# Moving the first token block's out-projection, residual and squares into the last sixteen attention steps of a hybrid encoder layer

### Which function is being tuned?

```
mod = silu(c) @ w_ada + b_ada ; sh1, sc1, g1, sh2, sc2, g2 = split(mod)
h = rms_norm(x) * (1 + sc1) + sh1
q_a, k_a, v_a, qk_m, v_m, o_m, gates = split(h @ w_in)
y_attn = axial rotary grouped-query attention (8 heads of 64, 2 key/value heads)
y_mem  = bidirectional mLSTM (4 heads of 128, chunks of time)
x = x + g1 * (concat(y_attn, y_mem) @ w_out)
h = rms_norm(x) * (1 + sc2) + sh2
x = x + g2 * ((silu(h @ w_gate) * (h @ w_up)) @ w_down)
out = rms_norm(x)
```

### What does the change do?

- `first_proj` now starts at FP = 495 and runs for 16 steps, two matmuls each: four steps a token tile, so that it covers tiles 0 to 3. It uses PSUM banks 7 and 5, and waits for DVE's reading of the tile before.
- DVE runs `residual1(0)` to `residual1(3)` at steps 499, 503, 507 and 511.
- ScalarE runs `square(5, 0..2)` between exps, ahead of exps 1004, 1012 and 1020; `square(5, 3)` follows the last exp.
- The transposes of attention block 30 move from step 501 to the seam, those of block 31 behind the third step of the FFN; DVE's copies of them follow, and both stores move to the FFN.
- DVE makes all four `norm1` ahead of attention's last output copies.
- SP loads the residual of tiles 2 and 3 first, then `fngb`, then the weights.

```diff
--- before.py
+++ after.py
@@ -684,7 +684,7 @@
                 pool_cf, pool_cb, pe_num, dve_raw = (sem(n) for n in ("pool_cf", "pool_cb", "pe_num", "dve_raw"))
                 dve_fin, pool_hq, pe_yt, dve_y4 = (sem(n) for n in ("dve_fin", "pool_hq", "pe_yt", "dve_y4"))
                 mb_in, g1_in, g2_in, fng_in, x5_in = sem("mb_in"), sem("g1_in"), sem("g2_in"), sem("fng_in"), sems("x5_in", 4)
-                FP = 503
+                FP = 495
                 FBs, FBbs = (ps[7], ps[5]), (psb[7], psb[5])
                 NS, T0, NI = 512, 4, 160
 
@@ -723,9 +723,9 @@
                     return "third", NI + t - 3 * NI - 1
 
                 turn_at = {}
-                for o in range(31):
+                for o in range(30):
                     T = 16 * (o + 1) + 4
-                    while fill_at(T)[0] != "third" or fill_at(T)[1] in third or (T >= FP - 8 and fill_at(T)[1] % 2):
+                    while fill_at(T)[0] != "third" or fill_at(T)[1] in third:
                         T += 1
                     third[fill_at(T)[1]] = ("turn_o", o)
                     turn_at[o] = T
@@ -850,7 +850,7 @@
                     load_kb(1)
                     load_vb(1)
                     for T in range(NS):
-                        for o in range(4 * NH, 31):
+                        for o in range(4 * NH, 30):
                             if T == turn_at[o] + 2:
                                 store_y(o)
                         if T == 48:
@@ -875,15 +875,15 @@
                             sp.wait_ge(y4_out[0], 16 * 7)
                             sp.dma_start(out=mb[:, 4:8, :], in_=mixv[:, 4:8, 0:512]).then_inc(mb_in, 16)
                         if T == 497:
+                            wait_M_left(sp)
+                            for tt in range(2, 4):
+                                load_x5(tt)
                             for i in range(2):
                                 sp.wait_ge(xa_out[i], 16 * 2 * NH)
                             sp.dma_start(out=fngb[:], in_=fng_d).then_inc(fng_in, 16)
                             sp.wait_ge(wcast, 16 * 88)
-                            wait_M_left(sp)
                             for n in range(4):
                                 load_w(n)
-                            for tt in range(2, 4):
-                                load_x5(tt)
                         if T < T0:
                             continue
                         kind, I = fill_at(T)
@@ -1119,14 +1119,17 @@
                         mm.then_inc(pe_half, 1)
 
                     def first_proj(m):
-                        hf_, k = m // 4, 4 + m % 4
+                        tt, hf_, k0 = m // 4, m % 4 // 2, 4 + 2 * (m % 2)
                         if m == 0:
                             pe.wait_ge(mb_in, 16)
                             pe.wait_ge(dve_y4, 16)
-                        if m == 4:
-                            pe.wait_ge(dve_yst, 31)
-                        mm = pe.matmul(ps[7 - 2 * hf_][:, :], mb[:, k, 0:128], wo[:, k, hf_ * 512:(hf_ + 1) * 512], start=(k == 4), stop=(k == 7))
-                        if k == 7:
+                            pe.wait_ge(dve_yst, 30)
+                            pe.wait_ge(dve_half, NU)
+                        if tt and k0 == 4:
+                            pe.wait_ge(dve_r1, 3 * (tt - 1) + hf_ + 1)
+                        for k in range(k0, k0 + 2):
+                            mm = pe.matmul(ps[7 - 2 * hf_][:, :], mb[:, k, tt * 128:(tt + 1) * 128], wo[:, k, hf_ * 512:(hf_ + 1) * 512], start=(k == 4), stop=(k == 7))
+                        if k0 == 6:
                             mm.then_inc(pe_o, 1)
 
                     pe.wait_ge(mask_in, 32)
@@ -1158,7 +1161,7 @@
                                 half_proj(I)
                             elif kind == "third":
                                 third_step(I)
-                        if FP <= T < FP + 8:
+                        if FP <= T < FP + 16:
                             first_proj(T - FP)
 
                 def act_stage2():
@@ -1184,6 +1187,8 @@
                     act.activation(out=EG[:].rearrange("p d c h -> p (d c h)"), in_=ps[5][:, 0:256], func=AF.Exp, scale=-1.0).then_inc(act_gate, 1)
                     act.activation(out=Aa[:], in_=IA[:], func=AF.Exp).then_inc(act_gate, 1)
                     for g in range(2, 2 * NS):
+                        if g in (2 * FP + 14, 2 * FP + 22, 2 * FP + 30):
+                            square(5, (g - 2 * FP - 14) // 8)
                         exp(g)
 
                 def out_copies(o):
@@ -1329,10 +1334,11 @@
                             dve.tensor_tensor(out=hn[:], in0=hf[:], in1=ssh[:].unsqueeze(2).broadcast_to([128, 8, 128]), op=ALU.mult).then_inc(dve_fin, 1)
 
                     for T in range(NS):
-                        if T == NS - 1:
+                        if T == FP + 4:
                             wait_M_left(dve)
-                            residual1(0)
-                        if T % 16 == 15:
+                        if T >= FP + 4 and (T - FP) % 4 == 0:
+                            residual1((T - FP) // 4 - 1)
+                        if T % 16 == 15 and T < NS - 1:
                             out_copies(T // 16)
                         if T == 300:
                             dve_mk_scale(scale2, 32, gffnT, 1)
@@ -1443,6 +1449,7 @@
                         for n in range(max(4, NJ * tb), NJ * (tb + 1)):
                             load_w(n)
                             if n == 8:
+                                store_y(30)
                                 store_y(31)
                         if tb + 1 < NB:
                             load_mix(tb + 1)
@@ -1487,15 +1494,11 @@
                         if ti == 0:
                             pe.wait_ge(mb_in, 16 * (tb + 1))
                         for hf_ in range(2):
-                            if tt >= 4:
-                                bank = 7 - hf_
-                                pe.wait_ge(dve_r1, 3 * (tt - 1) + hf_ + 1)
-                            else:
-                                bank = (7, 5)[hf_] if tt == 2 else (4, 6)[hf_]
-                                if tt >= 2:
-                                    pe.wait_ge(dve_r1, 3 * (tt - 2) + hf_ + 1)
-                                else:
-                                    pe.wait_ge(dve_osb, 63 + hf_)
+                            bank = 7 - hf_
+                            if tt == 4:
+                                pe.wait_ge(dve_osb, 64)
+                                pe.wait_ge(dve_yst, 32)
+                            pe.wait_ge(dve_r1, 3 * (tt - 1) + hf_ + 1)
                             k0 = 4 if tb < NH else 0
                             for k in range(k0, 8):
                                 mm = pe.matmul(ps[bank][:, :], mb[:, k, ti * 128:(ti + 1) * 128], wo[:, k, hf_ * 512:(hf_ + 1) * 512],
@@ -1516,19 +1519,14 @@
                         if tt:
                             pe.wait_ge(dve_x2, 3 * (tt - 1) + hf_ + 1)
                         if ti == 0 and hf_ == 0:
-                            pe.wait_ge(dve_osb, 64)
                             pe.wait_ge(dve_hid, NJ * (tb + 1))
                         for j in range(NJ):
                             mm = pe.matmul(ps[4 + hf_][:, :], hid[:, j, ti * 128:(ti + 1) * 128], wdT[:, j, hf_ * 512:(hf_ + 1) * 512],
                                            start=(j == 0), stop=(j == NJ - 1))
                         mm.then_inc(pe_d, 1)
 
-                    out_proj(1)
-                    turn_o(31, psb[0])
-                    for tt in range(2, 4):
-                        out_proj(tt)
-
-                    pe.wait_ge(dve_yst, 32)
+                    pe.wait_ge(dve_r1, 10)
+                    turn_o(30, psb[7])
                     for i in range(4):
                         pe.wait_ge(dve_xn5, i + 1)
                         for k in range(8):
@@ -1554,6 +1552,8 @@
                             for k in range(8):
                                 mm = pe.matmul(bu[:, :], wut[n % 4][:, k * 128:(k + 1) * 128], h2T[:, k, :], start=(k == 0), stop=(k == 7))
                             mm.then_inc(pe_u, 1)
+                            if n == 2:
+                                turn_o(31, psb[4])
                         if tb == 0:
                             pe.wait_ge(wd_in, 176)
                         more = tb + 1 < NB
@@ -1568,18 +1568,18 @@
                                 turn(tb + 1)
                             down(tt, 1)
 
+                def square(kind, tt):
...
                 def act_stage5():
-                    def square(kind, tt):
...
@@ -1588,8 +1588,7 @@
                                 act.activation(out=h2T[:, k, :], in_=psb[u][:, kk * 512:(kk + 1) * 512], func=AF.Identity,
                                                scale=scale2[:, k:k + 1], bias=sh2[:, k:k + 1]).then_inc(ev5_act, 1)
 
-                    for tt in range(4):
-                        square(5, tt)
+                    square(5, 3)
```

(13 more changed lines are left out.)

18 lines of the change are left out of this document (9 added, 9 removed).

### What does the profiler show before the change?

One profiled execution on the slowest core, in us unless ns is written; L12 is line 12 of the kernel. 1 busy time (PEld: TensorE's weight loads), 2 busy tenths in 40 slices (PEclk: granted clock), 3 DMA queues, 4 the chain that ended last, 5 costly groups with the idle time before them and its releaser, 6 DMA issues.

```text
span 2459.3 us, 55047 instructions; the slowest of 8 cores (2443.4 to 2459.3 us)
## 1 busy us (share of the span) xinstructions
PE 2244.9 (91%) x19329; PEld 1180.1 (48%) x19478; DVE 1100.4 (45%) x2096; ACT 1357.6 (55%) x1739; POOL 572.1 (23%) x872
## 2 busy tenths in 40 slices
PE   2999999888899999999898879999999999999997
PEld 1444444444555565555555434444444444444443
DVE  2656665211256666666555432424242425252522
ACT  1455544799999999999999941212121212121210
POOL 2323332111334454444333300101010101010100
PEclk9999999999999999999999989999999999999998
DMA  9723331533545544434221374343434343435241
GB/s 168 166 84 91 102 88 43 128 67 87 102 114 115 121 109 111 105 86 124 66 80 61 98 159 139 117 140 125 141 125 142 121 145 120 146 120 155 103 138 43
DMA packets 135130, 276.46 MB, mean 112 GB/s; under 512 B 16592, under 2 KB 45520, under 8 KB 132944
## 3 DMA queue, kind: packets, MB, share of 16 engines
q1 hardware_dynamic: 114464, 218.26, 29.9%
q0 software_dynamic: 20400, 54.67, 11.9%
HBM read 253.56 MB, written 68.71 MB: 131 GB/s over the span
## 4 chain that ended last, share of the span: by engine, by line
PE 55%; ACT 28%; issue 6%; DMA 5%; DVE 3%; SPq 2%; POOL 1%; ACTq 1%; DVEq 0%; another core or an unknown queue 0%; POOLq 0%
ACT s_PT L1170 26%; PE psall L1549 12%; PE psall L1555 12%; PE psall L1522 8%; PE psall L356 6%; PE psall L993 3%; PE psall L374 2%; PE psall L1012 2%; DMA out<-s_x2b 2%; PE psall L383 2%; PE psall L363 2%; DMA s_x<-xa_s 2%; PE psall L1501 1%; PE psall L388 1%; DMA s_convb<-convbT 1%
## 5 line engine op out<-in xcount | busy, mean ns | idle before, releaser
L1170 ACT ACTIVATE s_PT<-psall 128x1024 bf16<-128x1024 f32 x1024 | 944.6, 1101 | 11.3 <-PE psall L993 9.3
L993 PE MATMUL psall<-s_q_t,s_KT 64*128 64x512 bf16 x2048 | 402.2, 385 | 93.6 <-ACT s_PT L1170 85.9
L1601 ACT ACTIVATE s_sg<-psall 128x512 f32<-128x512 f32 x176 | 104.9, 596 | 465.2 <-PE psall L1549 465.2
L1012 PE MATMUL psall<-s_Vaug,s_PT 128*128 128x65 bf16 x8192 | 342.8, 195 | 3.4 <-issue 2.7
L1012 PEld LDWEIGHTS psall<-s_Vaug,s_PT 128*128 128x128 bf16 x8192 | 280.3, 98 | 121.0 <-issue 120.2
L1549 PE MATMUL psall<-s_KT,s_wgt 128*128 128x512 bf16 x1379 | 331.3, 380 | 5.8 <-ACT s_KT L1588 2.6
L1555 PE MATMUL psall<-s_KT,s_wut 128*128 128x512 bf16 x1381 | 330.0, 379 | 1.4
L1669 DVE TENSOR_TENSOR s_hid<-s_sg,psall 128x512 bf16<-128x512 f32 x176 | 120.8, 687 | 452.4 <-PE psall L1555 445.6
L1522 PE MATMUL psall<-s_wdT,s_hid 128*128 128x512 bf16 x1375 | 307.4, 379 | 5.0 <-DVE s_x2b L1643 2.3
L1549 PEld LDWEIGHTS psall<-s_KT,s_wgt 128*128 128x128 bf16 x1408 | 137.6, 98 | 172.5 <-issue 8.8
L1522 PEld LDWEIGHTS psall<-s_wdT,s_hid 128*128 128x128 bf16 x1408 | 136.9, 98 | 169.3 <-issue 6.1
(11 more groups left out here) (182 smaller groups left out, 2725.1 us busy)
## 6 DMA issues: line engine op xcount, KB each, us to landing
s_wgt<-wg_s SPq DMA_DIRECT2D x176, 256.0 KB, 2.7
s_wut<-wu_s SPq DMA_DIRECT2D x176, 256.0 KB, 2.7
s_xt<-x SPq DMA_DIRECT2D x36, 512.0 KB, 7.7
s_xt<-xa_s SPq DMA_DIRECT2D x26, 512.0 KB, 4.8
s_xt<-w_ada POOLq DMA_DIRECT2D x32, 256.0 KB, 5.3
s_QK<-qk_s SPq DMA_DIRECT2D x32, 256.0 KB, 4.6
out<-s_Osb POOLq DMA_DIRECT2D x16, 512.0 KB, 3.4
out<-s_x2b POOLq DMA_DIRECT2D x16, 512.0 KB, 4.0
```

The source lines that it names most:

```text
L993: mm = pe.matmul(ps[2 * sl + e][:, :], KT[hp:hp + 64, kt * 128:(kt + 1) * 128], q_t[qb % 2][hp:hp + 64, pr, :], start=True, stop=True)
L1012: mm = pe.matmul(ps[4 + 2 * e][:, qs * 65:(qs + 1) * 65], PT[g % 6][:, e * 512 + qs * 128:e * 512 + (qs + 1) * 128], Vaug[:, kt, e, :], st ...
L1170: act.activation(out=PT[g % 6][:], in_=psall[:, sl * 1024:(sl + 1) * 1024], func=AF.Exp, scale=0.125).then_inc(act_exp, 1)
L1601: act.activation(out=sg[n % 2][:], in_=ps[2 * (j % 2)][:, :], func=AF.Silu).then_inc(act_sg, 1)
```

### What were the times without the change?

| what | value |
|---|---|
| median of 3 runs | 2460.22 us |
| the profiled execution's own time | 2461.01 us |
| its span, slowest core (core 2) | 2459.3 us |
| spans of the 8 cores | 2443.4 to 2459.3 us |
| busy share of the span: TensorE, ScalarE, DVE, GpSimd | 91%, 55%, 45%, 23% |
| granted TensorE clock, mean of core 2 | 0.991 of full speed |

### What was predicted before the run?

ScalarE bounds attention; the seam before the FFN is a hole. Core 4's 20.9 us seam became 8.9 + 3.2 + 0.25 = 12.35, giving 2447.95 + 1.7 = 2449.7; with run variation (2448.9 to 2451.7), forecast 2449.5 us, range 2446 to 2456.

### Faster or slower?

About level: a run takes 0.43% less time than it did.

The changed kernel takes 2448.31 us (median of 4 runs, 2447.49 to 2450.95), the kernel before in the same comparison 2460.59 us (median of 4, 2458.56 to 2461.72). The ratio is 0.9957, with a 95% interval of 0.9944 to 0.997: faster by 12.3 us. In some executions of any of these kernels the cores of a die run at a lower granted clock and the time is some per cent longer; the medians, ratios and single times here are of the other executions.

What follows compares the result with a forecast made beforehand.

Steps and rivals of the forecast that it cites:

- The seam: From attention's last exp to the first FFN matmul: 8.9 us, instead of 24.6 on core 2 and 20.9 on core 4.
- fixed chain: From tile 3's residual addition to the FFN: addition, square, 1/rms, norm, eight transposes, evictions, taken as 8.19 us.
- Three squares: Squares of tiles 0 to 2 between attention's exps on ScalarE, paid in full: 1.06 us each, 3.2 us in all.
- Fills of two matmuls at nothing: Sixteen two-matmul fills on TensorE in attention cost the exps 0; upper end 0.20 us a fill, 3.2 us.
- Transposes in the FFN: Block 31's four transposes, moved into the FFN's third step, cost 0.25 us, at most 0.5.
- The loads: SP's queue: residual lands by 1420.7, first weight tile at 1421.9, eighth at 1450.3, all in time; cost 0.
- rival of late weights: FFN's fourth step waits up to 6 us for weights queued behind residual and fngb: 2451 to 2455.5 us; chance 0.08.
- The clock: FFN start: 3.7 us at 1.2 GHz, half of it lost; loss left as is, may be 0 or twice 1.8.
- the clock stays up: Rival: with the hole a third as long, the FFN starts without the low clock, up to 1.8 us less, 2447.7; chance 0.10.
- Which core is slowest: Across the cores' spans: core 4 slowest after the change at 2447.95 us, core 2 at 2447.0.
- The sum: Seam, squares and transposes, 8.9 + 3.2 + 0.25 = 12.35 us: core 2 loses 12.25 us, core 4 8.55 us.
- The slower rival: Late residual stalls square 2 and attention's exps: 2469 us at a 19.3 us stall, loss from 8.55 us; chance 0.05.

Runs made afterwards that it cites:

- e10: Changed kernel with one added wait: DVE's norm of tile 2 waits until GpSimd has finished tile 3's 1/rms; 2447.2 us (one run).
- e8: Changed kernel with the squares of tiles 0 to 2 made by DVE in attention instead of ScalarE; 2447.4 us, ratio 0.9949 against the kernel before.
- e4: Changed kernel with all four squares behind the last exp, none among the exps; 2447.0 us, ratio 0.9951 against the kernel before.
- e9: e8's kernel with projections over 13 steps instead of 16 and DVE doing the next tile's residual before this one's square; 2444.2 us.
- e7: Changed kernel unaltered, measured again on the same chip as e8 and e9; 2450.3 us, ratio 0.9961 against the kernel before.
- e1: Kernel before with only SP's order changed: residual of tiles 2 and 3 first, then fngb, then weights; 2455.4 us, ratio 0.999.
- e2: Changed kernel with SP's old load order, residual of tiles 2 and 3 last; 2461.0 us, ratio 1.0013 against the kernel before.

### Why was the prediction right, and where not?

**The seam: right in kind, 0.3 to 0.4 us short.** Forecast 8.9 us on every core, measured 9.2 to 9.3 where the first FFN matmul has its record. The last addition starts 0.70 to 0.72 us after the last exp (0.7 forecast). The chain behind it was taken over whole, 8.19 us, and is 8.58 on core 0. The step that failed is "fixed chain": it was not fixed, as moving the three norms beside the last tile's 1/rms put DVE in GpSimd's way (e10). On four of the cores with a full record it is 8.47 us, as there the last eight transposes ran at 2.4 GHz (0.61 us on core 3 instead of 1.01).

**Three squares: right.** 3.2 us forecast; 3.2 us on the quickest cores, and 2.9 us between the medians when e8 removed them. That they are paid in full also means that this part of the change did not gain: e4 without them in attention is no slower, as its seam grows by less. The only table load near the seam, in the changed kernel and in all experiments, is the silu's, behind the first FFN matmuls. The Trainium skill (ScalarE: Activation LUTs, Table sets: the hidden batching unit) charges a change of set, not of function; by the rows, square and exp share one here, and six loads of 1.28 us do not exist.

**Fills of two matmuls at nothing: right.** e4 has the sixteen fills and no square among the exps, and its quickest attention is 950.6 us against 950.5 before. At 13 denser steps (e9) 0.4 to 0.8 us appear, inside the bound of 0.20 us a fill.

**Transposes in the FFN: right in size.** Core 4 of the changed kernel, third and fourth steps:

```profile
1445.98 0.39 PE L978 MATMUL psall<-s_ident,s_ytok 128*128 128x128 bf16 x4
...
1447.93 1.89 PE L1553 MATMUL psall<-s_KT,s_wut 128*128 128x512 bf16 x8
```

From 1445.98 to 1447.93 are 1.95 us for four transposes and a gate group that takes 1.73 alone: 0.22 us, 0.25 forecast.

**The loads: right, and better than the bound.** The residual landed in 5.4 us, by 1410. Counted from its issue (1404.4 on core 0, 1401.9 in the forecast), the first weight tile, issued at 1405.7 and 15.2 us under way, landed after 16.6 us, forecast 20.0; the eighth after 43.7, forecast 48.4. It was there at 1448.1 and needed on core 0 at 1458.7. TensorE waited for no weight. The rival of late weights did not occur.

**The clock: nothing changed, as assumed.** The loss in the FFN's first step, its length over 3.45 us, is 1.3 to 2.8 us on the eight cores before (mean 2.0), 1.0 to 2.2 after (1.6), 1.2 to 3.0 in e7 (2.2). Core 0 after still has a stretch at 1.2 GHz:

```profile
1440.00:1443.00 3.00, 1.14 (x10) 0.78 (x8) 2.83 (x7) 1.91 (x3) 0.00 (x0) 0.50 1.04 211
```

The rival "the clock stays up" is not borne out. Across the kernels the FFN's length varies by 1 us with no relation to the seam.

**Which core is slowest: wrong.** The sum took core 4's long attention (960.6 us by its first and last exp) as its own property and let it lose 8.55 us. Afterwards core 4's attention is 953.7 and core 0's 962.9. What held is the mean over the cores: seam -11.8, attention +3.5, FFN -1.1, and 0.2 more ahead of attention, together -9.2 us; the forecast for a seam of 21.2 us is 8.9 + 3.2 + 0.25 - 21.2 = -8.85. Over all runs the mean span is 2442.0 us against 2450.9 of the kernel before beside e7, 8.9 us less. That the time itself came out within 1.2 us of the forecast of 2449.5 is in part luck: the sum stood on the long attention of one core in one execution, and in the executions after the change another core was late in its stead. Nor did the spans close up at the top: 2449.3 and 2444.7 us are the two longest. The two comparisons differ by as much (12.3 and 9.1 us), and that the load wait of 4.46 us on core 2 is worth as much in other runs was never certain: e1 puts all of the loads at 2.5 us at most.

**The slower rival: rightly rare.** Its mechanism exists. A stall above 8.55 us was to make the change a loss, and e2 with stalls of 10 to 12 us is one, by a little. The landing that goes with it was set too late, at 33 us after issue: 31.6 us were enough in e2, where the pair was also issued later, behind the weights.

### What carries over to other kernels?

Work that leaves a serial seam for a stage bounded by another engine is paid at that engine's price: put it on the engine with slack even at twice the duration (2.45 us of DVE beat 1.06 us of ScalarE, by 2.6 us of mean span for three tiles), or leave it in the seam: e4 was no slower than the change. A wait that moves into the row of a bounding engine turns every late load into a stall of the whole, so order the queue first and price both parts together. A chain copied from the trace keeps its length only if what the other engines do beside it stays the same.

### What did the runs show of the hardware that was not expected?

The cores go in pairs, 0 and 1, 2 and 3, and so on: in each profiled execution of the table one of a pair is 6 to 9 us longer. In e8:

```profile
core 0: 2435.4 us, clock 0.996
core 1: 2442.6 us, clock 0.994
core 2: 2435.2 us, clock 0.996
core 3: 2442.1 us, clock 0.994
```

Which of the two it is changes from run to run (after: 0, 2, 5, 6; e7: 0, 3, 4, 7). Of the 7.2 us between cores 0 and 1 of e8, 1.7 lie before attention, 2.1 in it and 3.7 in the FFN, less 0.3 of seam. The slowest core is thus the later one of some pair, with whatever else befell it. What the two share was not tested, and stays open.

Core 0 of the changed kernel lost most of its extra microseconds of attention in two places. Between 475 and 525 us ScalarE was busy 3.9 us less than core 4's, and TensorE stood 2.04 us for the load of `s_Vb`. As much went between 625 and 675 us, at a DMA share of 0.97 from 668 to 671 us:

```profile
670.29 0.22 PE L1012 MATMUL psall<-s_Vaug,s_PT 128*128 128x65 bf16 x2 [3.20 <-issue]
...
671.20 2.11 ACT L1173 ACTIVATE s_PT<-psall 128x1024 bf16<-128x1024 f32 x2 [3.34 <-PE psall L993]
```

TensorE stood 3.20 us for nothing that the profile shows, and the exps 3.34 us with it. Its cause is open too. Core 4 of the kernel before, on whose long attention the sum stood, lost its time in the same two stretches: 4.9 and 2.3 us of ScalarE's busy time against core 7.
